# The first feed-forward unit of a two-layer encoder step takes gate and up together, tile by tile

**Profile.** One profiled execution on the slowest core, in us unless ns is written; L12 is line 12 of the kernel. 1 busy time (PEld: TensorE's weight loads), 2 busy tenths in 40 slices (PEclk: granted clock), 3 DMA queues, 4 the chain that ended last, 5 costly groups with the idle time before them and its releaser, 6 DMA issues.

```text
span 1041.7 us, 16408 instructions; the slowest of 8 cores (1005.1 to 1041.7 us)
## 1 busy us (share of the span) xinstructions
PE 994.5 (95%) x6402; PEld 870.8 (84%) x6402; DVE 642.8 (62%) x980; ACT 494.2 (47%) x826; POOL 128.1 (12%) x151
## 2 busy tenths in 40 slices
PE   3999999999999999899999999999989999899996
PEld 2899999999999999887558999999966676576674
DVE  5634334333333566643677777677989887458875
ACT  5333232113232322345575755455577776557664
POOL 6300000000000245440004000000550000000000
PEclk9999999999999999999899888888999999778887
DMA  7543323332323222343306866666669999379990
GB/s 233 137 100 112 99 89 94 87 97 82 101 89 95 81 92 83 108 116 92 121 1 218 256 196 205 191 201 191 208 205 308 339 329 324 121 230 288 337 326 16
DMA packets 50604, 171.85 MB, mean 165 GB/s; under 512 B 6128, under 2 KB 9072, under 8 KB 50528
## 3 DMA queue, kind: packets, MB, share of 16 engines
q1 hardware_dynamic: 49488, 167.75, 52.0%
q0 software_dynamic: 1040, 3.05, 1.1%
HBM read 168.10 MB, written 1.63 MB: 163 GB/s over the span
## 4 chain that ended last, share of the span: by engine, by line
PE 83%; DVE 7%; DMA 5%; ACT 3%; issue 2%; SPq 0%; DVEq 0%; ACTq 0%
PE ps L442 19%; PE ps L443 19%; PE ps L444 19%; PE ps L449 12%; PE ps L450 5%; DVE wsplit L422 3%; DMA raw_spare<-in_w 3%; DVE sp L527 1%; PE ps L1138 1%; PE ps L1147 1%; DMA x<-in_x 1%; PE ps L1124 1%; PE ps L801 1%; ACT wsplit L410 1%; PE ps L1127 1%
## 5 line engine op out<-in xcount | busy, mean ns | idle before, releaser
L422 DVE TENSOR_TENSOR wsplit<-raw,wsplit 128x1024 fp32r<-128x1024 f32 (+1 forms) x175 | 216.4, 1256 | 39.5 <-ACT wsplit L410 39.3
L442 PE MATMUL ps<-sp,wsplit 128*128 128x264 f32 x736 | 211.2, 287 | 19.1 <-DVE wsplit L422 15.4
L410 ACT ACTIVATE wsplit<-raw 128x1024 fp32r<-128x1024 f32 (+1 forms) x175 | 178.2, 1040 | 81.5 <-PE ps L444 78.6
L443 PE MATMUL ps<-sp,wsplit 128*128 128x264 f32 x736 | 209.1, 284 | 0.0
L444 PE MATMUL ps<-sp,wsplit 128*128 128x264 f32 x736 | 208.9, 284 | 0.0
L422 DVE TENSOR_TENSOR wsplit<-raw_spare,wsplit 128x1024 fp32r<-128x1024 f32 x128 | 156.0, 1254 | 16.0 <-ACT wsplit L410 15.4
L449 PE MATMUL ps<-sp,wsplit 128*128 128x416 f32 x472 | 160.6, 402 | 2.3 <-DVE sp L527 1.4
L442 PEld LDWEIGHTS ps<-sp,wsplit 128*128 128x128 f32 x736 | 139.2, 189 | 21.6 <-issue 14.8
L443 PEld LDWEIGHTS ps<-sp,wsplit 128*128 128x128 f32 x736 | 139.4, 189 | 0.1
L444 PEld LDWEIGHTS ps<-sp,wsplit 128*128 128x128 f32 x736 | 138.6, 188 | 0.0
L410 ACT ACTIVATE wsplit<-raw_spare 128x1024 fp32r<-128x1024 f32 x128 | 129.7, 1050 | 8.0 <-DMA raw_spare<-in_w 5.1
(11 more groups left out here) (252 smaller groups left out, 1552.6 us busy)
## 6 DMA issues: line engine op xcount, KB each, us to landing
raw<-in_w SPq DMA_DIRECT2D x180, 512.0 KB, 4.6
raw_spare<-in_w SPq DMA_DIRECT2D x128, 512.0 KB, 7.9
x<-in_x SPq DMA_DIRECT2D x4, 528.0 KB, 10.2
l_park<-tab SPq DMA_DIRECT2D x1, 1024.0 KB, 12.2
kx<-krf POOLq DMA_DIRECT2D x2, 512.0 KB, 5.3
raw<-in_w SPq DMA_DIRECT2D x3, 256.0 KB, 2.9
w_bias<-l_park SPq DMA_DIRECT2D x16, 48.0 KB, 3.6
c_latT<-in_c_latT POOLq DMA_DIRECT2D x1, 512.0 KB, 3.9
```

The costliest lines, as they stand in the source:

```text
L410: nc.scalar.activation(hi, raw_, ACT.Copy).then_inc(w_hi, 1)
L422: nc.vector.tensor_tensor(lo, raw_, hi.bitcast(F32), ALU.subtract).then_inc(w_lo, 1)
L442: nc.tensor.matmul(out, w[0], xx[1], start=first, stop=False)
L443: nc.tensor.matmul(out, w[1], xx[0], start=False, stop=False)
```

**Timings so far.**

| what | before |
|---|---|
| time, median of 3 runs (lowest, highest) | 1019.33 us (1018.52, 1020.85) |
| span of the profiled execution, slowest core (core 3) | 1041.7 us |
| spans of all cores in it | 1005.1 to 1041.7 us |
| busy share of the span: TensorE, VectorE, ScalarE, GpSimd | 95%, 62%, 47%, 12% |
| chain that ended last: TensorE, VectorE, DMA, ScalarE | 83%, 7%, 5%, 3% |
| first matmul starts at | 14.79 us |
| second gate unit starts at about | 35.9 us |

**Computes.**

```python
x = x + FFN_RES * swiglu(rms_norm(x, P['ffn_norm1'][layer]), P['ffn1_w_gate'][layer],
                         P['ffn1_w_up'][layer], P['ffn1_w_down'][layer])
```

**Change tried.** The first unit runs gate and up together for each x tile: 12 matmuls behind one wait, into four banks. The first transfers are x tile 0, the constants, the first halves of weight pieces 0 and 1, x tile 1, x tiles 2 and 3, the second halves, then the rest of x. ScalarE squares the x tiles into spare memory and VectorE adds them up; GpSimd only sets the ones. The x tiles are split 528 columns at a time. ScalarE starts with a root on one column and calls a silu on one column behind the roots. TensorE does 15 matmuls on ones first. The reciprocals are mixed with the first gate's eviction.

```diff
-SECOND_SUM_BANK = {"mla": 6, "lat": 6}
+SECOND_SUM_BANK = {"ffn0": 6, "mla": 6, "lat": 6}
...
+FIRST_HALF, FIRST_TILES, WARM = PIECE // 2, TILES // 2, 15
+X_PARTS = [(0, 1), (1, 2), (2, 4), (4, 6), (6, 8)]
...
+    first_sq = place("first_sq", at["hid"] + 4 * T, DT * T)[:, :].rearrange("p (d t) -> p d t", t=T)
...
-            pe.wait_ge(summed, ACC_BASE[s] + (SUM_K[s] - 1) * len(SUM_COLS[s]) + h + 1)
+            pe.wait_ge(summed, DT - 1 if s == "ffn0" else ACC_BASE[s] + (SUM_K[s] - 1) * len(SUM_COLS[s]) + h + 1)
...
+    def pe_warm(pe):
+        pe.wait_ge(ones_set, 1)
+        for _ in range(WARM):
+            nc.tensor.matmul(ps[:, SUM_BANK, 0:P], ones[:, :], ones[:, :], start=True, stop=True)
+    def pe_first(pe):
+        names = [("gate", 0, 0), ("up", 0, 0)]
+        for k in range(DT):
+            pe.wait_ge(n_lo, 2 * (k + 1))
+            for j, name in enumerate(names):
+                if k < FIRST_TILES:
+                    pe.wait_ge(first_lo, j + 1)
+                    w = tuple(t[:, lot(k, P)] for t in split(j))
+                else:
+                    w = pe_weight(pe, name, k)
+                for h in range(2):
+                    last = mm3(bank(GROUP[name] + h)[:, 0:HT], w, normed("ffn0")(k, h), k == 0, k == DT - 1)
+                    if k == DT - 1:
+                        last.then_inc(mm_done, 1)
+    def act_first_half(act, p):
+        act.wait_ge(half_in[p], 16)
+        nc.scalar.activation(split(p)[0][:, 0:FIRST_HALF], raw(p)[:, 0:FIRST_HALF], ACT.Copy).then_inc(first_hi, 1)
+    def act_second_half(act, p):
+        act.wait_ge(landed[RAW_SLOT[p]], 16)
+        nc.scalar.activation(split(p)[0][:, FIRST_HALF:PIECE], raw(p)[:, FIRST_HALF:PIECE], ACT.Copy).then_inc(w_hi, 1)
+    def act_first_tile(act, d):
+        x_ready(act, "ffn0", d, 0)
+        nc.scalar.activation(spt[:, d * T:(d + 1) * T], x[:, d, :], ACT.Copy, scale=gain("ffn0", d)).then_inc(n_hi, 2)
+    def act_first_square(act, d):
+        nc.scalar.activation(first_sq[:, d, :], x[:, d, :], ACT.Square).then_inc(first_squared, 1)
+    def act_first(act):
+        act.wait_ge(ones_set, 1)
+        nc.scalar.activation(tmp[:, 0:1], ones[:, 0:1], ACT.Sqrt)
+        act.wait_ge(consts_in, 16)
+        act_first_tile(act, 0)
+        act_first_half(act, 0)
+        act_first_square(act, 0)
+        act_first_half(act, 1)
+        act_first_tile(act, 1)
+        act_first_square(act, 1)
+        act_first_tile(act, 2)
+        act_first_tile(act, 3)
+        act_second_half(act, 0)
+        act_second_half(act, 1)
+        act_first_square(act, 2)
+        act_first_square(act, 3)
+        act_first_tile(act, 4)
+        act_first_tile(act, 5)
+        act_first_square(act, 4)
+        act_first_tile(act, 6)
+        act_first_tile(act, 7)
+        act_first_square(act, 5)
+        piece_hi(act, 2)
+        act_first_square(act, 6)
+        act_first_square(act, 7)
+    def dve_first_half(dve, p):
+        dve.wait_ge(first_hi, p + 1)
+        hi, lo = (t[:, 0:FIRST_HALF] for t in split(p))
+        nc.vector.tensor_tensor(lo, raw(p)[:, 0:FIRST_HALF], hi.bitcast(F32), ALU.subtract).then_inc(first_lo, 1)
+    def dve_second_half(dve, p):
+        dve.wait_ge(w_hi, p + 1)
+        hi, lo = (t[:, FIRST_HALF:PIECE] for t in split(p))
+        nc.vector.tensor_tensor(lo, raw(p)[:, FIRST_HALF:PIECE], hi.bitcast(F32), ALU.subtract).then_inc(w_lo, 1)
+    def dve_first_tile(dve, d):
+        x_ready(dve, "ffn0", d, 0)
+        dve.wait_ge(n_hi, 2 * (d + 1))
+        nc.vector.scalar_tensor_tensor(out=spt[:, (DT + d) * T:(DT + d + 1) * T], in0=x[:, d, :], scalar=gain("ffn0", d),
+                                       in1=spt[:, d * T:(d + 1) * T].bitcast(F32), op0=ALU.mult, op1=ALU.subtract).then_inc(n_lo, 2)
+    def dve_first_add(dve, d):
+        dve.wait_ge(first_squared, d + 1)
+        if d > 1:
+            dve.wait_ge(summed, d - 1)
+        nc.vector.tensor_tensor(acc[:, :], first_sq[:, 0, :] if d == 1 else acc[:, :], first_sq[:, d, :], ALU.add).then_inc(summed, 1)
+    def dve_first(dve):
+        dve.wait_ge(consts_in, 16)
+        dve_first_tile(dve, 0)
+        dve_first_half(dve, 0)
+        dve_first_half(dve, 1)
+        dve_first_tile(dve, 1)
+        dve_first_tile(dve, 2)
+        dve_first_tile(dve, 3)
+        dve_second_half(dve, 0)
+        dve_second_half(dve, 1)
+        for d in (1, 2, 3):
+            dve_first_add(dve, d)
+        dve_first_tile(dve, 4)
+        dve_first_tile(dve, 5)
+        dve_first_add(dve, 4)
+        dve_first_tile(dve, 6)
+        dve_first_tile(dve, 7)
+        dve_first_add(dve, 5)
+        dve_first_add(dve, 6)
+        pieces_lo(dve, range(2, AHEAD))
+        dve_first_add(dve, 7)
+    def dve_first_gate(dve):
+        for h, (b, e) in enumerate(ALL):
+            dve.wait_ge(std_done, h + 1)
+            nc.vector.reciprocal(rstd[:, b:e], rstd[:, b:e]).then_inc(rstd_done, 1)
+            dve.wait_ge(rstd_done, h + 1)
+            nc.vector.tensor_tensor(gate[:, 0, b:e], dve_product(dve, GROUP["gate", 0, 0] + h, e - b), rstd[:, b:e], ALU.mult).then_inc(evicted, 1)
+            if h == 0:
+                pieces_lo(dve, ahead(("gate", 0, 0), 0))
...
-                pe_unit(pe, ("gate", i, n), 0, inputs, w, pe_normed(pe, s) if n == 0 else None)
-                pe_unit(pe, ("up", i, n), 0, inputs, w)
+                if (i, n) == (0, 0):
+                    pe_first(pe)
+                else:
+                    pe_unit(pe, ("gate", i, n), 0, inputs, w, pe_normed(pe, s) if n == 0 else None)
+                    if (i, n) == (0, 1):
+                        pe.wait_ge(std_done, 2)
+                    pe_unit(pe, ("up", i, n), 0, inputs, w)
...
+                if (i, n) == (0, 0):
+                    nc.scalar.activation(tmp[:, 1:2], ones[:, 0:1], ACT.Silu)
...
-                pieces_lo(dve, ahead(("gate", i, n), 0))
-                if n == 0 and sum_set:
+                if (i, n) == (0, 0):
+                    dve_first_gate(dve)
+                else:
+                    pieces_lo(dve, ahead(("gate", i, n), 0))
+                if n == 0 and i:
                     dve_rstd(dve, sum_set, main_r)
                 for h, (b, e) in enumerate(cols):
+                    if (i, n) == (0, 0):
...
-        for k in range(4):
-            sp.dma_start(x[:, 2 * k:2 * k + 2, :], a["x"][:, 2 * k:2 * k + 2, :]).then_inc(x_in[k], 16)
+        for k, (b, e) in enumerate(X_PARTS):
+            sp.dma_start(x[:, b:e, :], a["x"][:, b:e, :]).then_inc(x_in[k], 16)
             if k == 0:
                 sp.dma_start(consts[:, :], a["consts"]).then_inc(consts_in, 16)
-                sp.dma_start(ones[:, :], a["ones"]).then_inc(consts_in, 16)
-                load(sp, 0)
-            elif k == 1:
-                load(sp, 1)
+                for p in range(2):
+                    sp.dma_start(raw(p)[:, 0:FIRST_HALF], a["w"][p][:, 0:FIRST_HALF]).then_inc(half_in[p], 16)
+            elif k == 2:
+                for p in range(2):
+                    sp.dma_start(raw(p)[:, FIRST_HALF:PIECE], a["w"][p][:, FIRST_HALF:PIECE]).then_inc(landed[RAW_SLOT[p]], 16)
...
-        pe.wait_ge(consts_in, 32)
+        pe_warm(pe)
...
-        act.wait_ge(consts_in, 32)
-        for p in range(AHEAD):
-            piece_hi(act, p)
-            if p == 0:
-                for d in range(DT):
-                    norm_hi(act, "ffn0", d)
+        act_first(act)
...
-        dve.wait_ge(consts_in, 32)
-        for d in range(DT):
-            norm_lo(dve, "ffn0", d)
-            if d == 0:
-                pieces_lo(dve, range(1))
-        pieces_lo(dve, range(1, AHEAD))
+        dve_first(dve)
...
-        for d in range(DT):
-            pool_norm(pool, "ffn0", d)
+        nc.gpsimd.memset(ones[:, :], 1.0).then_inc(ones_set, 1)
```

More of the change, by code:

```diff
@@ L197 @@
     SUM_BASE[_name], ACC_BASE[_name], SQ_BASE[_name] = _s, _a, _q
+    if _name == "ffn0":
+        _s, _a = _s + len(_c), _a + DT - 1
+        continue
     _s, _a, _q = _s + len(_c), _a + SUM_K[_name] * len(_c), _q + (SUM_K[_name] - (_name != "cq")) * len(_c)
@@ L339, in program @@
         "consts_in", "ident_in", "tables_in", "rope_in", "one_in", "cache_in", "kr_in", "wb_in", "swa_in", "stored", "bias_out"))
-    x_in = [sem(f"x_in{k}") for k in range(4)]
+    x_in = [sem(f"x_in{k}") for k in range(len(X_PARTS))]
+    half_in = [sem(f"half_in{k}") for k in range(2)]
+    ones_set, first_hi, first_lo, first_squared = (sem(s) for s in ("ones_set", "first_hi", "first_lo", "first_squared"))
     landed = [sem(f"w_landed{k}") for k in range(RAW + SPARE)]
@@ L500, in x_ready @@
         if s == "ffn0":
-            eng.wait_ge(x_in[d // 2], 16)
+            eng.wait_ge(x_in[[b <= d < e for b, e in X_PARTS].index(True)], 16)
         elif s == "ffn1":
@@ L1925, in core_inputs @@
     consts[:, EPS_COL], consts[:, EPS_COL + 1], consts[:, EPS_COL + 2] = EPS, EPS * EPS * S_SCALE ** -2, EPS * EPS
```

(2 more changed lines are left out.)

**Predicted.** TensorE was taken to bound the kernel almost everywhere except its start. With the second gate unit about 9 us earlier, 1019.3 less 8.8, with about half a microsecond lost to waits, gave 1010.5 to 1011; predicted 1011 us, range 1007.5 to 1015.5.

**Outcome.** New time over old: 0.9888, so faster.

The ratio of the times after and before is 0.9888, with a 95% interval of 0.9844 to 0.9932: 11 us less, between 7 and 16. It compares two times of the changed kernel, 1005.63 and 1011.68 us, with four of the kernel before, 1018.52, 1019.33, 1020.85 and 1032.92 us; in two more runs of the changed kernel (1023.47 and 1115.47 us) some cores had a mean granted clock of 0.95 or less, and the ratio leaves these two out.

What follows compares the result with a forecast made beforehand.

Steps and rivals of the forecast that it cites:

- The second part: Kernel start: everything up to the second gate unit is on the path; that unit starts about 9 us earlier than 35.9.
- The first part: Kernel start: the chain of waits runs over x's transfer, VectorE's splitting of x, then the split of the up weights.
- a slower VectorE: Splits of x beside GpSimd's squares: 1.69 us per tile for seven tiles; with GpSimd idle, 1.25 us again.
- a chain of additions: VectorE at the start: additions of about 0.65 us between splits; the last sum of squares is ready at 25.5 us.
- The size of a split: VectorE at the start: one x tile takes 1.25 us with GpSimd idle, so two tiles take 2.5 us.
- landing of x tiles 2 and 3: Transfers at the start: these tiles land at about 11 us, and VectorE's order of work runs from there.
- an addition: VectorE at the start: each addition of squares takes about 0.65 us, three of them 2.0 us.
- the last 12 matmuls: TensorE in the first unit: they take 1.5 us, a quarter of the up unit's 6.1, and end at 24.
- The matmuls behind the last split: First unit: VectorE's splits end at about 22.3 us, and TensorE's last 12 matmuls follow in 1.5 us.
- From the start to the end: Behind the second gate unit: TensorE is the limit, so the start's gain carries to the end, 1019.3 less 8.8.
- extra waits: Whole kernel: the added waits lose about half a microsecond of the gain.
- the forecast's way to a slower kernel: Behind the start: less TensorE rest lowers the granted clock; one per cent less gives 1021 us; chance of slower 0.04.

**Why the prediction was right, and where it was off.**

**What sets the start.** The prediction said that the transfer of x, VectorE's splits and the splits of the weights set the start, and that everything up to the second gate unit is on the path. The second part held: the start of the second gate unit moved from 35.98 to 25.57 us (medians over the cores), and the issue of the bias row's transfer, some three units later, moved by the same 10.4 us. The first part was incomplete, as it left out GpSimd's own sum. The main cause of the gain is the sum of squares, taken off GpSimd. With it put back and all else changed the second gate unit began at 36.04 us, so nothing was gained; with it moved alone in the kernel before, it began at 30.48, so 5.5 us were gained, and the time was 0.9939 of before. GpSimd hurt twice. Beside it a 264-column split on VectorE took 885 ns on average instead of 486. And its sum was ready only at 34.6 us, as its last addition before shows (core 3):

```profile
33.89 0.74 POOL L560 TENSOR_TENSOR acc<-acc,sq 128x264 f32<-128x264 f32 x1
```

The changed kernel has the sum at 24.4 us (core 2). In the kernel before the up unit's matmuls ended at 34.08 us, about when the sum came. So two paths ended together, and shortening TensorE's alone won nothing.

**The rest of the gain.** Once the sum is early, taking gate and up together saves 4.5 us (gate and then up in the otherwise changed kernel: 30.03 us): TensorE waits 0.9 to 3.2 us for splits of x over the cores rather than 4.0 to 6.1, and it spends at most about 3 us at the lower granted clock rather than 3 to 14. The core on which that time was equal puts the order itself at about 3.4 us (the second gate unit begins 7.8 us behind the last split of x, in the changed kernel 4.4). With the first transfers coarse as before, the start is an estimated 2.4 us later (28.50 us, less 0.5 for a lower clock). With gate and then up, everything in the change but the squares moved the start by only 0.45 us (30.48 against 30.03), so the finer transfers seem to pay only when gate and up are taken together; no run tried them by themselves. The 4.5 and the 2.4 are not to be added; each is the price of taking one part away. The second bank for the sum matmuls saves 0.9 us at its place (1.8 us before, 0.89 after). The splits of whole tiles, the early root and silu and the mixed reciprocals were not run alone. The prediction gave no share to any part: it had the squares as a slower VectorE and as a chain of additions, and did not say that GpSimd's own sum would by itself have held the unit until 36 us.

**The size of a split.** The prediction put an x tile at 1.25 us on VectorE, from the 1.27 us that two half tiles took at first. It measured 0.68 to 0.77. This is the term that was mis-sized, and the reading behind it was wrong: it took that row, 11.70 to 12.97 us, for VectorE undisturbed, and GpSimd had begun to square beside it at 11.89. With GpSimd silent two 264-column splits take 0.90 us. For the six tiles behind the landing of x tiles 2 and 3 this is about 3 us too much. Two misses the other way took over 2 us of it back: these tiles landed at 12.05 us and were split by VectorE from 13.0 on, not 11, as ScalarE's copy (0.74 us) comes between and the prediction left it out, and an addition took 0.70 to 0.76 us, not 0.65. So the last split ended at 21.2 us (forecast 22.3), the last 12 matmuls at 24.75 (forecast 24), and the sum at 25.6 (forecast 26.5). That the forecast came within 1 us is in part luck, since errors of 3 and over 2 us had opposite signs.

**The matmuls behind the last split.** They were forecast to end 1.5 us behind it, so that VectorE sets the end. This step failed: they ended 3.5 us behind it. TensorE was busy without a pause from 18.6 to 24.75 us and at 21.2 us still had some 29 matmuls to do, more than two tiles. VectorE sets when the fifth tile is there (18.6 us), and from then on TensorE, with four tiles of 12 matmuls at 0.12 us, is the longer path. On all eight cores the second gate unit begins 4.4 us behind the last split, whether the granted clock had dipped before or not.

**From the start to the end.** The prediction carried 8.3 us to the end. Its own terms give 9.4 at the start (35.9 less 26.5); it rounded this to 9, then used 8.8, and took off half a microsecond for extra waits. At the load of the cached latents the medians over the cores are 412.1 us before and 401.7 after, still 10.4 us. At the issue of the window mask they are 574.04 and 565.25 us, so 8.8 us are left. The loss lies between these two, in the attention stage, and goes with the clock: from 400 to 560 us a granted clock below 1.00 took away 7.7 us of full clock before and 9.2 after, on average over the cores. It goes with it core by core too: core 5 is the only one that had more full clock there after (8.6 us taken away in place of 12.0), and the only one whose gain grew (from 9.8 to 12.55 us). No run shows whether the earlier start is what lowers the clock there. If it is, the forecast's way to a slower kernel, a lower clock behind an earlier start, was open here and cost about 1.5 us, not the 10 it was priced at. From that issue to the store of the output the cores took from 427 to 441 us before (cores 2 and 3 with their lower clock left out) and from 426 to 436 after; that spread is more than what the start's 10.4 us and the ratio's 11 differ by, so the runs do not say how much of the 8.8 us reached the end. The forecast of 1011 us stands against 1005.63 and 1011.68; its 8.3 us of gain lie inside the measured 7 to 16 and below the 11 in the middle.

The Trainium skill, "SBUF — State Buffer", section "SBUF: two separate sides", says that a VectorE operation with two SBUF inputs and a GpSimd operation that reads SBUF hold a shared port pair exclusively for a whole instruction, so one waits for the other. The trace agrees in direction: with the squares back on GpSimd its square goes from 0.63 to 1.08 us and VectorE's tile split from 0.76 to 1.09 us when they run together. It does not agree in size. Alone, splits start every 0.69 us and GpSimd's operations every 0.70, so strictly in turn a pair would need 1.39 us; together one of each was done every 1.1 us (17.1 to 21.6 us). The measured 1.1 us decides here.

**What to carry to other kernels.**

Where an engine off the path (here GpSimd, 12% busy) feeds one small sum that the next stage needs, look at when that sum is ready and not at the busy share; and price its neighbour's operations twice, alone and beside it. A reordering that fills TensorE's waits pays only once the last input of the stage is early: put the parts back one by one, since here all of them but one were worth nothing together (with the squares on GpSimd the second gate unit began at 36.04 us, as before). Read a start of some microseconds at a point just behind it, on all cores, because full times spread by more than the effect.

**What the runs showed that was not expected.**

The changed kernel begins with 15 matmuls on ones. They keep TensorE busy from 1.0 to 7.5 us, and the real matmuls behind them run at 0.12 us apart at once; then, with pauses of 1.3 and 1.9 us for data, the granted clock drops on five of eight cores (0.78 in 15 to 20 us on core 2). Without them the granted clock is recorded as 1.00 throughout, and yet the matmuls from 12.4 us on (core 1) are 0.22 us apart for over 3 us, as they are in the kernel before from 14.8 us: weight loads take 0.33 us there, and spacing and weight load are what they are where the record says 0.50. I read this as the lower level in a first stretch that the record misses; the spacing of the matmuls shows it. So 15 matmuls that look like a gain bought 0.2 us, less than the cores differ by: on core 2 the dip is over at 17.1 us, before VectorE has the fifth x tile ready (18.6 us), and the end is counted from there. The Trainium skill, "TensorE: Matmul & The Clock Gate", section "What's actually happening", calls the lower clock the default that activity releases; the spacing of 0.22 us and then 0.12 us under load agrees.
